# Two transformer blocks on one core: small f32 matmuls split into two halves of 64 stationary columns

**Profiler page.** One profiled execution on the slowest core, in us unless ns is written; L12 is line 12 of the kernel. 1 busy time (PEld: TensorE's weight loads), 2 busy tenths in 40 slices (PEclk: granted clock), 3 DMA queues, 4 the chain that ended last, 5 costly groups with the idle time before them and its releaser, 6 DMA issues. The chain is left out here.

```text
span 1493.1 us, 22206 instructions
## 1 busy us (share of the span) xinstructions
PE 1272.7 (85%) x8589; PEld 1007.3 (67%) x8592; DVE 701.6 (47%) x1271; ACT 462.4 (31%) x1011; POOL 421.4 (28%) x358
## 2 busy tenths in 40 slices
PE   7998689939999159899999999999788938998882
PEld 6786467838777148789989988788676834554440
DVE  5797773544444656563745527672124351111112
ACT  4543333214333244442242333423222311121110
POOL 5455211211110214212414234134334202333212
PEclk9998879959999669999999999999899958999896
DMA  7300261159997603101122212322022588999995
GB/s 267 113 0 1 101 237 31 43 225 370 373 389 299 209 7 127 57 1 63 67 76 99 71 68 75 115 85 84 29 103 71 223 361 344 420 418 419 421 382 183
DMA packets 65289, 262.39 MB, mean 176 GB/s; under 512 B 8456, under 2 KB 18312, under 8 KB 52384
## 3 DMA queue, kind: packets, MB, share of 16 engines
q1 hardware_dynamic: 54176, 233.73, 40.8%
q0 software_dynamic: 9216, 21.00, 4.0%
q10 hardware_dynamic: 1792, 6.29, 1.1%
HBM read 242.04 MB, written 29.43 MB: 182 GB/s over the span
## 5 line engine op out<-in xcount | busy, mean ns | idle before, releaser
L1703 POOL TENSOR_TENSOR block_w_lo<-block_w,block_w_hi 128x512 fp32r<-128x512 f32 x96 | 130.5, 1361 | 221.1 <-ACT block_w_hi L1681 221.1
L2381 PE MATMUL e_gu<-e_w,e_xT 128*64 128x256 f32 x896 | 112.1, 407 | 14.4 <-DMA e_w<-in_gu 13.7
L241 PE MATMUL dil_bank<-block_w_hi,xT_hi 128*128 128x512 f32 x288 | 116.9, 406 | 4.3 <-PEq L830 4.3
L1681 ACT ACTIVATE block_w_hi<-block_w 128x512 fp32r<-128x512 f32 x96 | 60.4, 631 | 183.0 <-PE dil_bank L243 117.6
L242 PE MATMUL dil_bank<-block_w_lo,xT_hi 128*128 128x512 f32 x288 | 115.1, 400 | 0.0
L243 PE MATMUL dil_bank<-block_w_hi,xT_lo 128*128 128x512 f32 x288 | 115.0, 399 | 0.0
L2381 PEld LDWEIGHTS e_gu<-e_w,e_xT 128*64 128x64 f32 x896 | 67.0, 146 | 51.3 <-DMA e_w<-in_gu 15.6
L241 PEld LDWEIGHTS dil_bank<-block_w_hi,xT_hi 128*128 128x128 f32 x288 | 78.0, 271 | 8.7 <-issue 4.7
L243 PEld LDWEIGHTS dil_bank<-block_w_hi,xT_lo 128*128 128x128 f32 x288 | 78.0, 271 | 4.1
L242 PEld LDWEIGHTS dil_bank<-block_w_lo,xT_hi 128*128 128x128 f32 x288 | 78.1, 271 | 3.9
L2443 DVE TENSOR_TENSOR e_prod<-e_sg,e_gu 128x128 f32<-128x128 f32 x32 | 9.2, 288 | 141.5 <-ACT e_sg L2474 141.5
(11 more groups left out here) (506 smaller groups left out, 3109.7 us busy)
## 6 DMA issues: line engine op xcount, KB each, us to landing
e_w<-in_gu SPq DMA_DIRECT2D x44, 2048.0 KB, 28.4
e_w<-in_dn SPq DMA_DIRECT2D x48, 1024.0 KB, 29.3
block_w<-in_w_dil SPq DMA_DIRECT2D x9, 2048.0 KB, 8.1
block_w<-in_w_out SPq DMA_DIRECT2D x4, 2048.0 KB, 8.9
block_w<-in_w_gates SPq DMA_DIRECT2D x4, 2048.0 KB, 9.3
w_t<-in_w_in_t SPq DMA_DIRECT2D x12, 512.0 KB, 3.5
slot_rows<-blank SPq DMA_DIRECT2D x12, 512.0 KB, 6.6
slot_rows<-e_y ACTq DMA_DIRECT2D x16, 384.0 KB, 10.0
```

The costliest lines, as they stand in the source:

```text
L241: pe.matmul(out, lhs[0], rhs[0], start=first, stop=False)
L1681: act.activation(wh[:, j % RING, 0:width[i]], k.w[:, slot, c, 0:width[i]], ACT.Copy).then_inc(hi_ready, 1)
L1703: pool.tensor_tensor(wl[:, j % RING, 0:width[i]], k.w[:, (q0 + i) % 2, c, 0:width[i]], wh[:, j % RING, 0:width[i]].bitcast(F32), ALU.subtr ...
L2381: ins = pe.matmul(gubank[t % 2][g * S:(g + 1) * S, 0:2 * FG], xT[t % 2][:, turned_at(c):turned_at(c) + S], w1_piece(slot.of[t], w, 2 * FG) ...
```

**Old kernel.**

| | before |
|---|---|
| median time | 1494.1 us |
| profiled execution, own time | 1494.92 us |
| its span | 1493.1 us |
| granted TensorE clock, mean | 0.917 |
| PE busy | 1272.7 us (85%), 8589 records |
| PEld busy | 1007.3 us (67%), 8592 records |
| VectorE busy | 701.6 us (47%) |
| ScalarE busy | 462.4 us (31%) |

**Reference program.**

```python
p = jax.nn.softmax(logits, -1)                  # selected attention, 8 heads of 64
out = jnp.einsum('bthk,btkd->bthd', p, v_sel)
y_diag = jnp.einsum('bclhn,bcshn,bhcls,bcshp->bclhp', Cc, Bc, Lmat, X)   # Lmat = exp(segsum(A))
e_logits = h @ w_re + b_re                      # router, 4 + 16 columns; second block 4 + 32
s = jnp.einsum('bqhd,bkhd->bhqk', qb, k) * scale      # latent attention, 8 heads, 96 wide
o = jnp.einsum('bhqk,bkhd->bqhd', jax.nn.softmax(s, -1), v)
s = jnp.einsum('nbqhd,nbkhd->nbhqk', qb, kb) * scale  # dilated attention, 3 patterns
o = jnp.einsum('nbhqk,nbkhd->nbqhd', p / den, vb)
```

**Patch.** Value products, scores, the segment and diagonal products of the state space part, and the router logits become two matmuls each. Each half takes 64 of the 128 stationary columns and all moving columns, and writes its half of the PSUM partitions. Nothing else changes.

```diff
+HALVES = (slice(0, HD), slice(HD, P))
+
+def halves(pe, out, lhs, rhs, first=True, last=True):
+
+    for r in HALVES:
+        ins = pe.matmul(out[r], lhs[:, r], rhs, start=first, stop=last)
+    return ins
...
-                            pe.matmul(bank[:, at:at + w], u["q"], u["keys"], start=True, stop=True)
+                            halves(pe, bank[:, at:at + w], u["q"], u["keys"])
...
-                            ins = pe.matmul(obank[t % 2][:, h * HD:(h + 1) * HD],
-                                            pT[:, m % 2, p * w + c * P:p * w + (c + 1) * P], v,
-                                            start=(c == 0), stop=(c == len(vs) - 1))
+                            ins = halves(pe, obank[t % 2][:, h * HD:(h + 1) * HD],
+                                         pT[:, m % 2, p * w + c * P:p * w + (c + 1) * P], v, c == 0, c == len(vs) - 1)
...
-                        ins = pe.matmul(b_seg[u % 2][:, q * P:(q + 1) * P], At[:, u % 2, q, :], k.c("upto"),
-                                        start=True, stop=True)
+                        ins = halves(pe, b_seg[u % 2][:, q * P:(q + 1) * P], At[:, u % 2, q, :], k.c("upto"))
...
-                        ins = pe.matmul(b_y[:, cols], MT[:, u % 2, q, :], X[:, c % 2, cols], start=True, stop=True)
+                        ins = halves(pe, b_y[:, cols], MT[:, u % 2, q, :], X[:, c % 2, cols])
...
-                        ins = pe.matmul(logits_bank(tt), xT[:, c, tt * P:(tt + 1) * P], wr[:, c, :],
-                                        start=(c == 0), stop=(c == KD - 1))
+                        ins = halves(pe, logits_bank(tt), xT[:, c, tt * P:(tt + 1) * P], wr[:, c, :], c == 0, c == KD - 1)
```

**Predicted.** TensorE was taken to set the pace in the latent and dilated attention. About 80% of 8 to 25 us from value products, 2 us from segment, diagonal and router products and zero from scores gave 1480 us, 14 less, range 1467 to 1491.

**After the run.** The edit saved 1.6% of the run time.

The changed kernel takes 1471.3 us (median of 4 runs, 1466.69 to 1476.58) against 1495.96 us: a ratio of 0.9839, 95% interval 0.9817 to 0.9861, or 24 us less. The profiled execution took 1476.58 us, the longest of the four and the one with the lowest granted clock of TensorE (0.922 on average, the others 0.928 to 0.935).

The account below looks back on a forecast made before the run.

Parts of the forecast that it names:

- price of a value product: Value products of the attentions: four records of 181 or 121 ns replace 210 ns, saving 29 to 89 ns on each of 280.
- the latent attention pays in full: Latent attention: TensorE sets the pace, busy 42.41 of the 43 us from 637 on.
- The forecast's 80%: Value products: about 80% of 8 to 25 us counted, since the selected attention, TensorE busy 48.51 of 55 us, also waits.
- the 2 us for segment, diagonal and router products: State space part and routers: 128 short products in chains with VectorE, given 2 us of gain.
- scores gain nothing: Attention scores: wide ones take 972 ns in either form, narrow dilated ones already run two heads side by side; zero counted.
- later stages move up whole: Stages after the edited ones: they follow TensorE and should move up whole; no separate size given.
- The rival of the forecast: Scores cost 50 ns more on 160 products, value products lose their 8 us in waits: 1500 us; slower by over 0.5%: 0.06.

**Why the prediction was right, and what it mis-sized.**

**The forecast of 14 us less had the right side and mechanism; the time fell by 24 us, a ratio of 0.9839 (0.9817 to 0.9861).** The main cause is the value products of the three attentions. With them alone in halves the kernel took 1484.43 us against 1495.87 (ratio 0.9904, 0.9875 to 0.9933): 14.4 us less by the ratio, 11.4 by the medians, which is 60 or 46% of the gain. With the same halves ordered so that neighbours write the same partitions it took 1495.81 us, no gain at all (ratio 1.0003, 0.9986 to 1.002); in the traces the three attentions took 342.7 us before, 334.6 with alternating halves, 346.7 in that order and 332.3 with the whole change. So the gain rests on two half products that write different partitions running side by side; the shorter weight load alone, with the widths changing as often, costs 4 us there. The Trainium skill, TensorEngine Tiling (Array Packing), Key Properties, says that different tiles can load weights and multiply in parallel; the trace agrees, with alternating records that start in pairs 6 ns apart, a pair every 58 ns, where the other order starts one record every 58 ns.

**The price of a value product was right.** The forecast took 45 ns a record, or 30 if it falls with the columns, from expert products that had the form already, in place of 105 ns: 29 to 89 ns saved a product, 8 to 25 us in all, about 80% of it realised. In the dilated attention the sixteen records of four products start 38 ns apart on average, and with the turn before them four products save 0.22 us, 55 ns each; that stage went from 226.3 to 220.0 us.

**That the latent attention pays in full because TensorE is nearly always busy there was wrong.** It went from 49.5 to 49.0 us, although its value products cover 5.7 us less. The forecast left out a price that only appears when full-width and half-width matmuls alternate: around each change of width the next matmul starts later, about 0.10 us more between turn and values and as much between values and full-width scores. A head with 384 keys took 1.70 us before, 1.73 with value products alone in halves, and 1.65 with the scores halved too, which moves one change of width to the mask. The Trainium skill, TensorEngine Tiling (Array Packing), Key Properties, says that a change of tiling mode drains TensorE; the trace agrees, with 0.17 us of waits on the weight path before value products, where the kernel before has none. The forecast's 80% is not what the traces show. At 55 ns, 280 products would give 15.4 us; the three attentions gave 8.1 us of it with value products alone and 10.4 us with the whole change, 53 and 68%, and most of what is missing lies in the latent attention, not in the selected one that the forecast had in mind.

**What the forecast mis-sized is the 10 us on top of its 14.** Two things were missed, and neither is settled to the microsecond.

The first is the 2 us for segment, diagonal and router products. The router logits alone took 7.2 us off by the ratio (1490.89 us, ratio 0.9952, 0.9933 to 0.9972), 5.0 by the medians. The router's products move only 20 or 36 columns, so the full-width load weighs even more: eight of them fell from 1.87 to 1.13 us. And the clock: before, the last eight of the second router ran at a granted clock of 0.50, the lower level of 1.2 GHz, and took 3.60 us; halved, they ran at 1.00 and took 1.13. Segment and diagonal products were not timed by themselves, and what they give stays open: values and logits together make 21.6 us and the change without its scores 22.7 by the ratios, 16.4 and 21.0 by the medians, while the state space stretch was only 0.9 us shorter in the trace of the whole change (60.7 to 59.8).

The second is the clock, for which the forecast had no term. In the traces, three stretches of projections and gates without any edit were 5.3 of the 18.4 us shorter, at a higher granted clock (the first of them 47.0 us at 0.93 and 44.7 at 1.00). The timed executions say the same: over the 22 of the kernel before, the time falls by about 1.1 us for each 0.001 of mean granted clock (a fitted line; its ends are 1487.17 us at 0.926 and 1501.37 at 0.915), and their median clock is 0.918, that of the changed kernel 0.928. An estimate from these numbers puts about 11 of the 24 us down to the clock and 13 to the work, close to the 14 of the forecast. How much of the higher clock the edit brought about, as at the second router, and how much is chance was not tested. The range of 1467 to 1491 held the result of 1471.3, but in part by luck: the sum in it had nothing for the clock.

**That scores gain nothing was right within the measurement:** with the scores whole again the ratio was 0.9848 (0.9823 to 0.9872), against 0.9839 with all of the change.

**That later stages move up whole held but for the second router.** With the logits alone halved the gather of the first expert's rows was issued 7.3 us earlier and took 10.9 us instead of 6.8, since it lands just behind the expert weight loads issued before it (0.2 to 0.5 us after the last of them). Of 5.5 us less TensorE time from the start of that output stage to the first expert product (68.61 to 63.09 us busy), 1.4 us arrived. This is read from the traces; moving the weight loads was not tried.

**The rival of the forecast fell.** It had the doubled records of the scores not overlap, at 50 ns more on each of 160 score products, and the value products lose their gain in waits, for 1500 us. The halved scores cover 63.2 us where the whole ones covered 66.7, so no 8 us were added, and the three attentions together got 10.4 us shorter. It took the order without alternation to lose that, and even then the time only came back to what it was before.

**What to carry to other kernels.**

An f32 matmul with few moving columns and 128 stationary ones can be split into halves of 64 that write the two partition halves, alternating. Here it paid with 20 to 64 moving columns, where the weight load is a large part of the product, and gave nothing that could be told from noise for scores with 128 to 512. Count the changes of width around it: keep matmuls of one width together, or the changes eat the gain, as in the latent attention. Look for such matmuls in short serial steps too (a router here), and check what the stage after them waits for before counting their gain. Compare the granted clock of stretches that you did not edit before you put a whole difference down to the edit.

**What the runs showed of the hardware.**

- In the value products of the dilated attention, halves that write the same partitions started 56 ns apart on average, alternating halves 38 ns, full-width records 116 ns (0.93 us for eight); these averages take in the first load and the change of width. In between, alternating halves started in pairs every 58 ns, the others singly every 58 ns.
- A change between 128 and 64 stationary columns cost TensorE about 0.10 us before and behind the value products of the latent attention. The weight load behind it then waits: the waits of the mask loads there went from 1.9 us to 15.7 us when the scores before them were halved, and were 1.9 us again with full-width scores.
- A shorter run of products can keep the clock: the last eight logits products of the second router ran at a granted clock of 0.50 in all three traces with whole logits and at 1.00 in all three with halved ones. At the first router it did so in two of those three; in the trace of the whole change the last two groups ran at about 0.50.
- One kernel on one core is granted different clocks: over 22 executions of the kernel before, the mean went from 0.926 (1487.17 us) to 0.915 (1501.37 us).
